# The scratch of the expert index lookup: SBUF or PSUM

**Profiler page.** How to read it: one execution, slowest core, us unless ns; L and a number is a source line. 1 busy time by engine, 2 the same in 40 slices (tenths; PEclk the granted TensorE clock), 3 DMA queues, 4 the chain that set the end, 5 groups by cost and what they waited for, 6 DMA issues and landing times.

```text
span 2092.7 us, 41309 instructions
## 1 busy us (share of the span) xinstructions
PE 2044.6 (98%) x15346; PEld 1873.8 (90%) x15346; DVE 1252.0 (60%) x2056; ACT 1008.0 (48%) x1321; POOL 1449.3 (69%) x592
## 2 busy tenths in 40 slices
PE   8999999999999999999999979999999999999998
PEld 8998999999999988888879979999999988888886
DVE  4147369961555599953337537995255569994333
ACT  5566555444344444445456565544444444444443
POOL 6655778998777777754447537899877777775442
PEclk9999999999999999999999989999999999999999
DMA  7433445455544455565554324555554444455553
GB/s 270 152 121 111 161 155 179 166 183 183 171 170 161 161 173 173 173 219 186 193 182 167 107 80 157 183 168 183 175 170 170 165 165 171 169 172 180 188 184 130
DMA packets 96259, 351.99 MB, mean 168 GB/s; under 512 B 11072, under 2 KB 11328, under 8 KB 95808
## 3 DMA queue, kind: packets, MB, share of 16 engines
q1 hardware_dynamic: 95184, 345.92, 48.8%
q10 hardware_dynamic: 1008, 5.13, 0.7%
HBM read 349.96 MB, written 1.05 MB: 168 GB/s over the span
## 4 chain that ended last, share of the span: by engine, by line
PE 90%; POOL 4%; DVE 2%; issue 1%; DMA 1%; ACT 1%; SPq 0%; POOLq 0%; DVEq 0%; ACTq 0%
PE ps L585 28%; PE ps L586 27%; PE ps L587 27%; POOL wlo L528 4%; PE ps L899 3%; DMA ring<-in_weights 1%; PE ps L883 1%; PE ps L815 0%; DVE act L1619 0%; PE ps L562 0%; PE ps L732 0%; PE ps L712 0%; PE ps L692 0%; PE ps L721 0%; ACT whi L1042 0%
## 5 line engine op out<-in xcount | busy, mean ns | idle before, releaser
L528 POOL TENSOR_TENSOR wlo<-ring,whi 128x1024 fp32r<-128x1024 f32 x584 | 1441.5, 2476 | 610.6 <-ACT whi L1236 449.9
L1236 ACT ACTIVATE whi<-ring 128x1024 fp32r<-128x1024 f32 x536 | 566.3, 1060 | 836.3 <-PE ps L587 809.9
L585 PE MATMUL ps<-hhi,whi 128*128 128x256 f32 x2176 | 620.2, 285 | 7.4 <-POOL wlo L528 5.7
L586 PE MATMUL ps<-hlo,whi 128*128 128x256 f32 x2176 | 615.7, 283 | 0.0
L587 PE MATMUL ps<-hhi,wlo 128*128 128x256 f32 x2176 | 615.5, 283 | 0.0
L585 PEld LDWEIGHTS ps<-hhi,whi 128*128 128x128 f32 x2176 | 417.4, 192 | 9.4 <-issue 5.4
L586 PEld LDWEIGHTS ps<-hlo,whi 128*128 128x128 f32 x2176 | 417.7, 192 | 0.0
L587 PEld LDWEIGHTS ps<-hhi,wlo 128*128 128x128 f32 x2176 | 417.5, 192 | 0.0
L585 PE MATMUL ps<-whi,shi 128*128 128x512 f32 x1024 | 408.6, 399 | 2.9 <-DVE slo L1789 2.9
L587 PE MATMUL ps<-whi,slo 128*128 128x512 f32 x1024 | 406.0, 396 | 0.0
L586 PE MATMUL ps<-wlo,shi 128*128 128x512 f32 x1024 | 405.9, 396 | 0.0
(11 more groups left out here) (266 smaller groups left out, 2404.4 us busy)
## 6 DMA issues: line engine op xcount, KB each, us to landing
ring<-in_weights SPq DMA_DIRECT2D x651, 512.0 KB, 3.2
act<-in_const SPq DMA_DIRECT2D x1, 2752.0 KB, 13.6
act<-in_const ACTq DMA_DIRECT2D x1, 2372.0 KB, 9.7
xres<-in_x SPq DMA_DIRECT2D x4, 256.0 KB, 4.4
act<-in_keys ACTq DMA_DIRECT2D x1, 1024.0 KB, 4.8
out<-act ACTq DMA_DIRECT2D x2, 512.0 KB, 2.6
ring<-in_weights SPq DMA_DIRECT2D x2, 256.0 KB, 4.3
act<-in_fgain ACTq DMA_DIRECT2D x1, 512.0 KB, 3.4
```

The source lines that it names most:

```text
L528: pool.tensor_tensor(wlo[:, j, :], ring[:, j, :], whi[:, j, :].bitcast(F32), ALU.subtract)\
L585: pe.matmul(dst, wide[0], narrow[0], start=start, stop=False, skip_group_check=True)
L586: pe.matmul(dst, wide[0], narrow[1], start=False, stop=False, skip_group_check=True)
L1236: eng.activation(whi[:, j, :], ring[:, j, :], ACT.Copy).then_inc(hi_ready[j], 1)
```

**Starting point.**

| | us |
|---|---|
| median of 3 runs | 2094.12 |
| the profiled execution | 2094.46 |
| its span | 2092.7 |
| TensorE busy | 2044.6 (98%) |
| GpSimd busy | 1449.3 (69%) |
| VectorE busy | 1252.0 (60%) |
| ScalarE busy | 1008.0 (48%) |

**Computes.**

```python
v1, i1 = lax.top_k(s1, PEER_TOPK)        # 128 scores of the first key half
v2, i2 = lax.top_k(s2, PEER_TOPK)        # 128 of the second
cand_s = v1[..., :, None] + v2[..., None, :]      # 16 x 16 candidates
cand_i = i1[..., :, None] * N_KEYS + i2[..., None, :]
top_s, pos = lax.top_k(cand_s, PEER_TOPK)
idx = jnp.take_along_axis(cand_i, pos, axis=-1)
g = jax.nn.softmax(top_s, axis=-1)
h = einsum(u_tab[idx], xb)
a = gelu(h) * g
y = einsum(a, v_tab[idx])
```

**Change tried.** The comparison matrix `eq` (128x2048, float32), the digits as integers (`posab`) and as floats (`posf`) lie in PSUM instead of SBUF. `eq` fills banks 2 to 5, `posab` and `posf` share bank 6. The indices as floats (`idxf`), `iota16`, `pos`, and the result `esel` stay in SBUF. No instruction is added, removed or moved in the program, and no wait changes.

```diff
-        posab = small[:, 256:512].rearrange("p (c h k) -> p c h k", c=2, h=HEADS).bitcast(U32)
-        posf = small[:, 512:768].rearrange("p (c h k) -> p c h k", c=2, h=HEADS)
+        posab = ps[:, 6, 0:256].rearrange("p (c h k) -> p c h k", c=2, h=HEADS).bitcast(U32)
+        posf = ps[:, 6, 256:512].rearrange("p (c h k) -> p c h k", c=2, h=HEADS)
...
-                big = work[:, 0:2048]
+                big = ps[:, 2:6, :].rearrange("p b c -> p (b c)")
                 eq = big.rearrange("p (m a) -> p m a", a=TOPK)
                 eq4 = big.rearrange("p (h k a) -> p h k a", h=HEADS, k=TOPK)
```

**After the run.** About level: a run takes 0.35% less time than it did.

The kernel after takes 2086.63 us (median of 7 runs, 2085.76 to 2087.9), against 2094.12 us before (median of 7 runs, 2093.23 to 2095.23): 7.49 us less, a ratio of 0.9965 with a 95% interval of 0.9955 to 0.9974. The profiled execution took 2086.14 us, with a span of 2084.3 us.

A forecast was written before the change was run, and what follows sets the result against it. TensorE was taken as the limit before and after, with its idle time in the two lookup blocks on the path that sets the end: 2094.1 - 5.6 = 2088.5 us, range 2087.6 to 2090.3.

The forecast's parts named there:

- GpSimd, held up by VectorE, was what starved TensorE: In the lookups GpSimd's subtraction takes 3282 ns instead of 2403, too slow for TensorE's slot every 2.84 us.
- the forecast's 2.84: In the U stages, us per 128x1024 weight slot on TensorE: 169 matmuls in 20 us, 24 for a slot.
- one SBUF operand doesn't matter to GpSimd: In the lookups, comparison and product with one SBUF operand take about 2.25 us each, and GpSimd stays at 2.4 us.
- VectorE's accesses to banks 2 to 6 of PSUM hold up the matmuls that write banks 0 and 1: Rival in the lookups: the idle time stays, time 2094.1 us; chance of landing within 0.2% 0.12.
- VectorE's shorter chain: VectorE's lookup chain shortens by 34 us in all, worth nothing by itself, since TensorE doesn't wait for the result.
- The idle time was taken as 5.69 us: TensorE's idle time in the two lookup blocks, 2.85 + 2.84 us, lies on the path that sets the end; gain 5.6 us.
- The 0.1 us kept back for the operations left in SBUF: Each token half's SBUF cast and subtraction may hold GpSimd for a microsecond; its spare 0.4 us per slot takes that up.

**Why the forecast had the cause right and the size too small.**

**GpSimd, held up by VectorE, was what starved TensorE: right, and the main cause of the gain.** Before the change, the comparison and the product of the lookup read two SBUF operands each. They and GpSimd's subtractions of weight slots took turns: the comparison 4.4 us instead of 2.3, the subtraction up to 4.47 us, with a mean of 3.28 in the lookup instead of 2.40. TensorE uses a slot in 2.88 us (24 matmuls, 0.12 us apart; the forecast's 2.84 came of counting the matmuls that overlap the edges of its stretch), so it ran dry. With one operand of each moved to PSUM, the subtraction takes 2.40 us through the lookups, TensorE has no gap, and the run is 7.49 us shorter. The counter-test is a kernel with matrix and digits in PSUM whose comparison and product read two SBUF operands all the same, and so no longer look the indices up: it took 2096.77 us, and 41 matmuls fewer than in the kernel after fit into the stretch of each lookup.

**It was forecast that one SBUF operand doesn't matter to GpSimd: right.** For these two-input operations it is the number of SBUF inputs that counts, and not the place of the result. A comparison with two SBUF inputs that writes PSUM takes 4418 ns, and one with a single SBUF input that writes SBUF takes 2287 ns. By the Trainium skill, page "SBUF — State Buffer", section "Who interferes with whom", a VectorE instruction with two SBUF inputs contends with a GpSimd instruction that reads SBUF, and one with at most one SBUF input outside the 2-port modes does not; these two numbers agree. The forecast had also named, as a danger, that VectorE's accesses to banks 2 to 6 of PSUM hold up the matmuls that write banks 0 and 1. That does not show: in the kernel after no matmul of either lookup starts late.

**VectorE's shorter chain was said to be worth nothing: right.** With the comparisons tripled in PSUM, 36.7 us more of VectorE work, the time was 2087.02 us. The chain itself became shorter than forecast, by 48.7 us of VectorE's busy time and not 34: the 34 are the comparisons and products, and the small operations on the digits, which had waited too, were left out of the sum. It cost the forecast nothing.

**The idle time was taken as 5.69 us, of which 5.6 were to be won: wrong, and this is the step that failed.** I subtracted TensorE's busy time from the length of the stretches. A matmul is drawn 0.28 us long though the next can start 0.12 us after it, so every stall hides 0.16 us under the drawn end of the matmul ahead of it, and the slow start behind it, 0.22 us to the next matmul, counts as busy. By the late starts TensorE lost 3.78 + 3.74 = 7.52 us. The 2094.12 us of the kernel before less 7.52 are 2086.60 us, and 2086.63 was measured. The counts beside the busy times would have shown it: 463 matmuls at 0.12 us make 55.6 of 59 us, and 271 make 32.5 of 36, which leaves 3.4 + 3.5 = 6.9 us, nearer to 7.5 than 5.69 is. By the Trainium skill, page "Perfetto Trace Analysis", section "Identifying the Most-Contended Engine", matmul busy share is not a good measure of how close a kernel is to the chip's limit, because pipelined instructions look smaller in the trace, and the busy share of the weight loads is named among the better ones. Here the busy column was a poor measure of idle time as well, but the other way round: the matmuls are drawn longer than their spacing, and the column hid 1.8 us. The column of the weight loads left 3.54 + 3.51 = 7.05 us idle, closer to what was lost.

**The 0.1 us kept back for the operations left in SBUF was not needed.** One cast and one subtraction for each token half stay in SBUF. It was they that waited, up to 2.45 us instead of 0.29; GpSimd's longest subtraction in the first lookup was 2.42 us, and TensorE had no gap. The range was too narrow at its lower end because it allowed for a gain that fell short, and not for one that the idle column had hidden.

**What to carry to other kernels.**

Where GpSimd makes something that TensorE needs for every tile, look for VectorE operations at the same time whose duration is about twice what their element count needs, and count their SBUF inputs; moving one of the inputs to PSUM was enough here, and either half of the change alone gave nearly all of it. A producer that is slowed costs only what exceeds its spare time plus what it has made ahead (here the first matmul came late only some 23 us into the lookup), so remove collisions until it keeps up and expect nothing from the rest. Price a stall of TensorE by the matmuls that are missing, times their spacing, and not by the idle column.

**What had not been expected of the hardware.**

Half of the cure cures all, which the prediction did not ask. With the matrix alone in PSUM the time was 2087.49 us, with the digits alone 2086.96, with both 2086.63, and these ranges overlap. GpSimd's mean in the lookup was 3282 ns before, 2893 and 2933 with one half, and 2402 with both, while TensorE uses a slot in 2880; the slots made ahead covered the little by which the two halves lie above that.

Small operations wait as long as large ones. In the kernel before, shifting 128 integers from SBUF to SBUF took between 280 and 2318 ns; writing the result to PSUM instead, it took 295 ns in all four cases. These are the two groups, minimum, median and maximum in ns, before and after.

```profile
L1720 DVE TENSOR_SCALAR work<-work x4: 280/1303/2318, 390.7 to 1403.6; 128x128 uint32<-128x128 uint32 x4
```

```profile
L1720 DVE TENSOR_SCALAR ps<-work x4: 295/295/295, 390.0 to 1390.7; 128x128 uint32<-128x128 uint32 x4
```

The four cases of the kernel after don't prove it by themselves, since the two shifts between the token halves fell between two subtractions there. The kernel with the digits alone in PSUM does better: its shift at 410.52 us started 0.23 us into a subtraction of 2.46 us and did not wait, while the cast from SBUF to SBUF two instructions later did.

```profile
410.29 2.46 POOL L528 TENSOR_TENSOR wlo<-ring,whi 128x1024 fp32r<-128x1024 f32 x1
```

```profile
410.52 0.29 DVE L1720 TENSOR_SCALAR ps<-work 128x128 uint32<-128x128 uint32 x1
410.72 0.28 DVE L1721 TENSOR_SCALAR ps<-work 128x128 uint32<-128x128 uint32 x1
410.92 1.99 DVE L1722 CAST work<-work 128x256 f32<-128x256 uint32 x1
```

The shift has a single tensor input, so the count of inputs alone doesn't explain it. By the Trainium skill, page "SBUF — State Buffer", section "Who interferes with whom", `copy`, `cast` and `tensor_scalar` can enter 2-port modes, in which they contend with GpSimd, and whoever comes second waits for the whole of the other's instruction. The wait of the shift and the cast from SBUF to SBUF agrees; no run here isolates the mode.
